# Finishing order of two matrix products and the way the output leaves, in a one-layer decoder step

**Profiler page.** One profiled execution on the slowest core, in us unless ns is written; L12 is line 12 of the kernel. 1 busy time (PEld: TensorE's weight loads), 2 busy tenths in 40 slices (PEclk: granted clock), 3 DMA queues, 4 the chain that ended last, 5 costly groups with the idle time before them and its releaser, 6 DMA issues.

```text
span 505.4 us, 9073 instructions; the slowest of 8 cores (503.8 to 505.4 us)
## 1 busy us (share of the span) xinstructions
PE 471.0 (93%) x3929; PEld 382.9 (76%) x3929; DVE 194.9 (39%) x514; ACT 131.1 (26%) x310; POOL 21.5 (4%) x15
## 2 busy tenths in 40 slices
PE   2599999999999999999999899999999999999991
PEld 1355696666666587888887777777999999999980
DVE  1111240249875000112025778784387212112252
ACT  1122560115162110010104555552051111111122
POOL 1000000109010000000000000000000000000000
PEclk9999999999999999999999999999999999999996
DMA  8999989551064040201103954440659999899803
GB/s 213 333 310 299 333 249 319 202 182 67 1 186 148 2 114 1 83 1 40 45 1 95 333 188 168 166 169 1 228 190 283 294 279 307 294 294 291 293 7 42
DMA packets 13576, 89.09 MB, mean 176 GB/s; under 512 B 1696, under 2 KB 2864, under 8 KB 3296
## 3 DMA queue, kind: packets, MB, share of 16 engines
q1 hardware_dynamic: 12672, 81.34, 49.9%
q0 software_dynamic: 864, 7.17, 4.7%
HBM read 87.12 MB, written 1.38 MB: 175 GB/s over the span
## 4 chain that ended last, share of the span: by engine, by line
PE 88%; DVE 4%; DMA 3%; ACT 1%; issue 1%; SPq 0%; DVEq 0%
PE ps L1241 17%; PE ps L1133 17%; PE ps L1386 16%; PE ps L1396 8%; PE ps L1067 6%; DMA area_k<-in_w_x 3%; PE ps L1364 3%; PE ps L1136 3%; PE ps L1261 2%; PE ps L1213 2%; PE ps L1048 2%; PE ps L1308 2%; PE ps L1282 2%; PE ps L1265 2%; PE ps L1115 1%; PE ps L1286 1%
## 5 line engine op out<-in xcount | busy, mean ns | idle before, releaser
L1241 PE MATMUL ps<-ring,area_h 128*128 128x256 f32 (+1 forms) x384 | 86.5, 383 | 1.1 <-ACT area_k L886 1.1
L1133 PE MATMUL ps<-area_h,ring 128*64 128x342 f32 (+1 forms) x768 | 85.0, 380 | 0.0
L1241 PEld LDWEIGHTS ps<-ring,area_h 128*128 128x128 f32 x384 | 71.9, 190 | 13.8 <-issue 1.9
L1133 PEld LDWEIGHTS ps<-area_h,ring 128*64 128x64 f32 x768 | 53.6, 136 | 29.4 <-issue 4.2
L1386 PE MATMUL ps<-area_k,ring 128*128 128x131 f32 (+1 forms) x640 | 73.4, 275 | 0.0
L1386 PEld LDWEIGHTS ps<-area_k,ring 128*128 128x128 f32 x640 | 72.6, 191 | 0.0
L1396 PE MATMUL ps<-area_h,ring 128*128 128x129 f32 x352 | 40.9, 275 | 0.0
L1396 PEld LDWEIGHTS ps<-area_h,ring 128*128 128x128 f32 x352 | 40.1, 192 | 0.0
L1067 PE MATMUL ps<-area_h,area_k 128*128 128x342 f32 x96 | 33.7, 496 | 4.4 <-DMA area_k<-in_w_x 3.0
L800 DVE TENSOR_SCALAR area_p<-area_v,vec 128x131 f32<-128x131 f32 x22 | 6.4, 289 | 70.6 <-ACT area_v L1009 70.4
L1067 PEld LDWEIGHTS ps<-area_h,area_k 128*128 128x128 f32 x96 | 18.7, 206 | 16.6 <-issue 7.5
(11 more groups left out here) (260 smaller groups left out, 589.3 us busy)
## 6 DMA issues: line engine op xcount, KB each, us to landing
ring<-in_w_up SPq DMA_DIRECT2D x22, 1024.0 KB, 6.7
ada_ring<-in_w_ada SPq DMA_DIRECT2D x12, 1024.0 KB, 12.1
area_h<-in_w_ada SPq DMA_DIRECT2D x12, 1024.0 KB, 6.3
ring<-in_w_down SPq DMA_DIRECT2D x11, 1024.0 KB, 6.6
area_h<-in_x SPq DMA_DIRECT2D x4, 1026.0 KB, 13.5
ring<-in_w_out SPq DMA_DIRECT2D x4, 1024.0 KB, 6.8
ring<-in_w_q SPq DMA_DIRECT2D x3, 1024.0 KB, 16.4
ring<-in_w_k SPq DMA_DIRECT2D x3, 1024.0 KB, 15.2
```

Source lines behind the costliest of these rows:

```text
L1133: last = mm(ps[j * HD:j * HD + HD, b + bank, off:off + cols], w[:, k, half + h * HD:half + h * HD + HD], hT[:, k, j * (HK - 1) + at:j * (H ...
L1241: last = mm(ps[:, n % 6, 0:v_cols(u)], hT[:, k, t * P:t * P + P], w[:, k], start=k == 0, stop=k == KT - 1)
```

**Starting point.**

| what | value |
| --- | --- |
| median of three runs | 507.12 us |
| profiled execution: its own time, span of its slowest core | 507.24 us, 505.4 us |
| spans of the eight cores | 503.8 to 505.4 us |
| mean granted clock of the cores | 0.99 |
| PE busy | 471.0 us, 93% of the span |
| DVE, ACT busy | 194.9 us (39%), 131.1 us (26%) |
| chain that ended last: PE, DVE, DMA, ACT | 88%, 4%, 3%, 1% |

**Computes.**

```python
def layer_norm(x, g, b):
    mu = xf.mean(-1, keepdims=True)
    var = jnp.square(xf - mu).mean(-1, keepdims=True)
    return (xf - mu) * lax.rsqrt(var + LN_EPS) * g + b

# decoder_layer, after the adaLN modulation and the three head groups (fox, sb, lru)
mix = jnp.concatenate([fox, sb, lru], axis=-1) @ w_out           # (T,1024) @ (1024,1024)
x = layer_norm(DN_ALPHA * x + g1 * mix, ln1_g, ln1_b)
h2 = x * (1 + sc2) + sh2
ua, ub = jnp.split(h2 @ w_up, 2, axis=-1)                        # (T,1024) @ (1024,5632)
uc, ffn_conv_new = causal_dwconv(ua, ffn_conv_prev, w_ffn_conv, b_ffn_conv)
ffn = (jax.nn.gelu(uc) * ub) @ w_down                            # (T,2816) @ (2816,1024)
x = layer_norm(DN_ALPHA * x + g2 * ffn, ln2_g, ln2_b)            # the output y
```

**Patch.** Four things are altered. The last down unit is done bank by bank (both weight halves for tiles 0 to 2, then 3 to 5, then 6 and 7) and signals after each bank. The last w_out unit does tile 6 over all of its inner tiles, signals, and then does tile 7, which moves to a PSUM bank of its own (bank 0, beside tile 0's place). ACT writes y tiles 0, 1, 2, 3, 4 and 6, and DVE only 5 and 7. The y tiles go to a buffer in which they lie without gaps, and leave in four transfers of two tiles.

```diff
+        y_buf = area_k[:, 0:KT * NY].rearrange("p (k n) -> p k n", k=KT)
...
         def out_bank(m):
-            b = min(m, KT - 2)
-            return ps[:, b, (m - b) * NO:(m - b) * NO + NO]
+            return ps[:, 0, NO:2 * NO] if m == KT - 1 else ps[:, m, 0:NO]
...
-            for m in range(KT):
-                sp.wait_ge((y_act, y_ready)[m % 2], m // 2 + 1)
-                sp.dma_start(o["y"][:, m], res[:, m, 0:NY]).then_inc(stored, 16)
-            sp.wait_ge(stored, 16 * KT)
+            for n, m in enumerate(pairs_of_tiles):
+                sp.wait_ge(y_act, (2, 4, 5, 6)[n])
+                if n >= 2:
+                    sp.wait_ge(y_ready, n - 1)
+                sp.dma_start(o["y"][:, m], y_buf[:, m]).then_inc(stored, 16)
+            sp.wait_ge(stored, 16 * len(pairs_of_tiles))
...
-            residual(lambda m: unit_done("out", m // 2), out_bank, 2 * KT, x_own, NQ)
+            residual(lambda m: (out_six, 1) if m == KT - 2 else unit_done("out", m // 2), out_bank, 2 * KT, x_own, NQ)
...
             for m in pairs_of_tiles:
                 normal(2, m)
                 k = m.stop - 1
-                v.tensor_scalar(res[:, k, 0:NY], cen[:, k, 0:NY], ...).then_inc(y_ready, 1)
+                if k < 5:
+                    continue
+                v.tensor_scalar(y_buf[:, k], cen[:, k, 0:NY], ...).then_inc(y_ready, 1)
...
-            for n, m in enumerate(pairs_of_tiles):
-                act.wait_ge(hat_ready, len(pairs_of_tiles) + n + 1)
-                k = m.start
-                a.activation(res[:, k, 0:NY], cen[:, k, 0:NY], ACT.Identity, ...).then_inc(y_act, 1)
+            for k in (0, 1, 2, 3, 4, 6):
+                act.wait_ge(hat_ready, len(pairs_of_tiles) + k // 2 + 1)
+                a.activation(y_buf[:, k], cen[:, k, 0:NY], ACT.Identity, ...).then_inc(y_act, 1)
...
-                for k in mix_order:
-                    if k == WT - 1:
-                        pe.wait_ge(fox_done, H // 2)
-                    for m in range(pair.start, pair.stop):
-                        last = mm(out_bank(m), w[...], mix[:, k], start=k == WT and m < KT - 1, stop=k == WT - 1, ...)
+                for tiles in ((range(6, 7), range(7, 8)) if g == KT // 2 - 1 else (range(pair.start, pair.stop),)):
+                    for k in mix_order:
+                        if k == WT - 1:
+                            pe.wait_ge(fox_done, H // 2)
+                        for m in tiles:
+                            last = mm(out_bank(m), w[...], mix[:, k], start=k == WT, stop=k == WT - 1, ...)
+                    if tiles.start == KT - 2 and len(tiles) == 1:
+                        last.then_inc(out_six, 1)
...
-                for k in range(2):
-                    p = 2 * g + k
-                    pe.wait_ge(gate_out, p + 1)
-                    for m in range(KT):
-                        last = mm(ps[:, m // 3, ...], w[...], gated[:, p], start=p == 0 and m % 3 == 0, stop=p == FT - 1, ...)
-                        if p == FT - 1 and (m % 3 == 2 or m == KT - 1):
-                            last.then_inc(down_done, 1)
-                if g < FT // 2 - 1:
-                    last.then_inc(w_used, 1)
+                ends = g == FT // 2 - 1
+                for tiles in ((range(3), range(3, 6), range(6, KT)) if ends else (range(KT),)):
+                    for k in range(2):
+                        p = 2 * g + k
+                        pe.wait_ge(gate_out, p + 1)
+                        for m in tiles:
+                            last = mm(ps[:, m // 3, ...], w[...], gated[:, p], start=p == 0 and m % 3 == 0, stop=p == FT - 1, ...)
+                    last.then_inc(down_done if ends else w_used, 1)
```

More of the change, by code:

```diff
@@ L233, in hybrid_core @@
                              "d_bc_mm", "d_zt", "d_exp", "d_tot", "d_tot_mm", "d_weights", "d_pv_mm", "d_pv_out", "d_pv_tr", "d_pair_ready", "d_done")]
+        out_six = sem("out_six")
         res_ready, mean_mm, cen_ready, sq_ready, var_mm, std_ready, hat_ready, h2_act, h2_ready = [
@@ L836, in _ @@
                 k = m.stop - 1
-                v.tensor_scalar(res[:, k, 0:NY], cen[:, k, 0:NY], v_of("ln2_g")[:, k:k + 1], v_of("ln2_b")[:, k:k + 1], ALU.mult, ALU.add).then_inc(y_ready, 1)
+                if k < 5:
+                    continue
+                v.tensor_scalar(y_buf[:, k], cen[:, k, 0:NY], v_of("ln2_g")[:, k:k + 1], v_of("ln2_b")[:, k:k + 1], ALU.mult, ALU.add).then_inc(y_ready, 1)
         @block.scalar
@@ L1023, in _ @@
             deviation(2)
-            for n, m in enumerate(pairs_of_tiles):
-                act.wait_ge(hat_ready, len(pairs_of_tiles) + n + 1)
-                k = m.start
-                a.activation(res[:, k, 0:NY], cen[:, k, 0:NY], ACT.Identity, scale=v_of("ln2_g")[:, k:k + 1], bias=v_of("ln2_b")[:, k:k + 1]).then_inc(y_act, 1)
+            for k in (0, 1, 2, 3, 4, 6):
+                act.wait_ge(hat_ready, len(pairs_of_tiles) + k // 2 + 1)
+                a.activation(y_buf[:, k], cen[:, k, 0:NY], ACT.Identity, scale=v_of("ln2_g")[:, k:k + 1], bias=v_of("ln2_b")[:, k:k + 1]).then_inc(y_act, 1)
         @block.tensor
@@ L1358, in _ @@
                     pe.wait_ge(late_mod, 1)
-                for k in mix_order:
-                    if k == WT - 1:
-                        pe.wait_ge(fox_done, H // 2)
-                    for m in range(pair.start, pair.stop):
-                        last = mm(out_bank(m), w[:, k, m % 2 * P:m % 2 * P + P], mix[:, k], start=k == WT and m < KT - 1, stop=k == WT - 1, skip_group_check=True)
+                for tiles in ((range(6, 7), range(7, 8)) if g == KT // 2 - 1 else (range(pair.start, pair.stop),)):
[3 more added lines that the diff above has]
+                        for m in tiles:
+                            last = mm(out_bank(m), w[:, k, m % 2 * P:m % 2 * P + P], mix[:, k], start=k == WT, stop=k == WT - 1, skip_group_check=True)
+                    if tiles.start == KT - 2 and len(tiles) == 1:
+                        last.then_inc(out_six, 1)
                 last.then_inc(w_used, 1)
@@ L1391, in down @@
                 begin("down", g)
-                for k in range(2):
-                    p = 2 * g + k
-                    pe.wait_ge(gate_out, p + 1)
-                    for m in range(KT):
-                        last = mm(ps[:, m // 3, m % 3 * NY:m % 3 * NY + NY], w[:, k, m * P:m * P + P], gated[:, p],
-                                  start=p == 0 and m % 3 == 0, stop=p == FT - 1, skip_group_check=True)
-                        if p == FT - 1 and (m % 3 == 2 or m == KT - 1):
-                            last.then_inc(down_done, 1)
-                if g < FT // 2 - 1:
-                    last.then_inc(w_used, 1)
+                ends = g == FT // 2 - 1
[4 more added lines that the diff above has]
+                        for m in tiles:
+                            last = mm(ps[:, m // 3, m % 3 * NY:m % 3 * NY + NY], w[:, k, m * P:m * P + P], gated[:, p],
+                                      start=p == 0 and m % 3 == 0, stop=p == FT - 1, skip_group_check=True)
+                    last.then_inc(down_done if ends else w_used, 1)
             up(0)
```

**Predicted.** PE bounds the kernel as a whole, but the change acts at joints where serial chains set the time. The terms 0.4 + 0.95 + 0.5 + 0.8 + 2.0 = 4.65 us, shaded slightly, gave 502.7 us, range 501.3 to 504.6 us.

**After the run.** The kernel now needs 0.83% less time.

| | kernel before | changed kernel |
| --- | --- | --- |
| median of eight runs | 506.96 us | 502.94 us (502.31 to 503.79) |
| ratio | 1 | 0.9917, 95% interval 0.9907 to 0.9928 |
| profiled execution: own time, span | 507.24 us, 505.4 us | 502.31 us, 500.5 us |
| spans of the eight cores | 503.8 to 505.4 us | 499.6 to 500.5 us |
| mean granted clock | 0.990 to 0.993 | 0.995 to 0.997 |

The change is faster by 0.83%, about 4.2 us. The last two experiments first ran while the kernel before itself took over 534 us; they were run again on another chip, where it took 505.72 us and not 507.51 us as beside the other experiments, and only these second runs are used.

The account below looks back on a forecast made before the run.

Parts of the forecast that it names:

- The last w_out unit: First joint: tile 6 completes about half a unit earlier, leaving only tile 7's half of 0.86 us behind: 0.4 us gained.
- The last down unit: Second joint: first bank signalled after 12 of 32 matmuls, not 22; residuals start 1.1 us earlier, counted as 0.95 us.
- The y tiles on ScalarE: Between the normalisations: two of DVE's 0.35 us y writes leave, bringing the last ACT y forward by 0.5 us.
- The queue of issues: At the end, four issues of 0.43 us no longer queue behind the ready tile: 0.8 us gained.
- The landing: Last issue to end, 5.6 us: half the transfers in flight and rows twice as long give about 2 us less.
- The strongest way to a slower kernel: PE clock near 0.98 instead of 0.99 over the ConvFFN's 120 us and landing doubled, giving 508.5 us; chance of slower 0.02.
- the 0.99 and 0.98 of the forecast: PE's granted clock over the 120 us of the ConvFFN: near 0.98 instead of 0.99 in the slower case.

Follow-up runs that it names:

- The last two experiments: Kernel before with only the dense buffer and four transfers: 0.9938; changed kernel with four 516-byte-row transfers and y tiles shared evenly: 0.9985.
- the other experiments: Changed kernel with eight transfers: 0.9974; with four transfers of short rows: 0.9993; with both products in old order: 0.9939; with y tiles shared evenly: 0.9900.

**Why the prediction was right.**

The forecast was 502.7 us, the time 502.94 us, inside the range of 501.3 to 504.6 us. The main cause of the gain of 4.2 us is the longer rows of the output transfers, 1,032 bytes in place of 516: the buffer without gaps and the four transfers alone, added to the kernel before, gave a ratio of 0.9938 (about 3.1 us), and the full change with the gaps put back into its buffer, so that its four transfers again carried 516-byte rows, gave 0.9993 in place of 0.9917, no gain.

- **The last w_out unit: 0.4 us forecast, 0.37 us found.** One of the last two residual tiles was to move inside the unit. Tile 6's residual now runs inside the unit, and only tile 7's 0.48 us of VectorE work is left behind it. From the unit's start to the first up matmul pass 7.70 and not 8.07 us.
- **The last down unit: 0.95 us forecast, 0.83 us found, for another reason.** The residuals were to start 1.1 us earlier, and do start 1.11 us earlier, counted from the 64 down matmuls. The forecast took VectorE's wait for the second bank as what would cut the gain. It is TensorE's own order: the sixteen matmuls of the means stand behind the whole unit. In the profile's chain of waits they took 2.64 us before, held up by residuals, and take 1.80 us after, 0.11 us each, with no wait. The difference of 0.84 us is all that an earlier residual could give. The line of the means in the chain before, and the chain after, in order of time:

```profile
488.42 2.64 PE ps L1340 x16
```

```profile
479.64 7.15 PE ps L1405 x64
486.78 1.80 PE ps L1344 x16
488.58 0.02 issue
488.61 0.44 DVE area_k L733
```

- **These two ends of products together** are worth about 1.1 us in time: with both products in their old order the change gave 0.9939 in place of 0.9917, intervals that overlap slightly.
- **The y tiles on ScalarE: 0.5 us forecast. The step is right up to the last tile and fails behind it.** Two writes taken from VectorE were to bring the last tile, and the end with it, forward. The last y tile is written 3.00 us after the first normalisation and not 3.52 us. But with the tiles shared evenly the kernel took 502.3 us, ratio 0.9900 against 0.9917 with overlapping intervals: the half microsecond is not seen at the end. Earlier tiles send the four transfers closer together (1.7 against 2.5 us from the first issue to the last), and in the profiled executions the time from the last issue to the end is then 4.08 and not 3.45 us. ScalarE has also become the engine in the chain there, with six writes in 2.48 us.
- **The queue of issues: 0.8 us forecast, 0.71 us found.** Four issues of 0.43 us were no longer to queue. The last of eight issues came 0.78 us after its tile; the last of four comes 0.07 us after.
- **The landing: 2 us forecast, 1.91 us found in the mean over the cores.** The forecast read the time from the last issue to the end on the slowest core, 5.6 us; on the slowest cores of the two executions it became 4.4 us, 1.2 us less. Two reasons were given, half the transfers and rows twice as long; only the rows hold. Four transfers of 516-byte rows took 8.4 us from the last issue to the end, more than the 6.0 us of the kernel before, whereas four of 1,032-byte rows took 4.1 us, with the same bytes. The Trainium skill, in "DMA: Bandwidth & Descriptors", section "Specifications", puts the least transfer for full rate at 512 bytes. If a row counts as such a transfer, rows of 516 bytes are above that; they cost the whole gain here, so the measurement decides.
- **The strongest way to a slower kernel did not come about.** It was a lower clock in the ConvFFN and a doubled landing. The ConvFFN stretch kept its length (111.16 and 111.15 us), with a granted clock of 1.00 (2.4 GHz) in both kernels, so the 0.99 and 0.98 of the forecast were no figures of that stretch, and the landing became shorter although each transfer carries twice the bytes. Nor does the forecast say what its 508.5 us is added up from: with 1.2 us for the clock, its terms give 508.0 us if the fastest landing of 2.3 us doubles and 510.1 us if the median of 4.4 us does.

That the time came out within 0.3 us of the forecast is in part luck. The 0.5 us of the y tiles and the 2 us of the landing are not independent terms as the sum had them: as far as single executions show, the closer transfers lengthened the landing again by about the half microsecond by which the last tile came earlier. With the tiles shared evenly the time from the last issue to the end was 2.5 us shorter than before (3.45 against 5.99 us in the mean), more than the 2 us of the forecast, and so the missing half microsecond of one term was made up by the other.

**What to carry to other kernels.**

At the end of a kernel that runs on all cores, count the rows that the last transfers write and make each row longer by laying neighbouring tiles side by side; halving the number of transfers alone was worth nothing here. When the work ahead of a burst of transfers is made faster, look at the landing too, as a closer burst can land later by as much as it was sent earlier (here 0.6 us later for 0.5 us, in one execution each). When an in-order engine has both the product and the sums that follow it, an earlier start of the step between them gains only until that engine has no wait left.

**What the runs showed of the hardware that was not expected.**

The time of a packet is not a property of its size. On the slowest cores, with 1,032-byte rows it was 53 ns in the full change, whose four transfers start within 1.6 us, and 44 to 45 ns where they start within 2.5 us (with the y tiles shared evenly, and with the transfers alone, on two chips); with 516-byte rows it was 55 ns in the kernel before, and 96 ns when the same rows were sent in four transfers within 1.8 us. At equal bytes, twice the rows never took less engine time in the slowest cores compared here.

Whether the eight cores hinder one another there was not isolated. One trace hints at it: with the y tiles shared evenly and long rows, core 0 sent first (from 492.7 us of its own span) and core 1 last (from 495.7 us), and their landings had medians of 1.8 and 2.0 us, while those of the other six, between them in time, had 2.7 to 3.2 us. Each span counts from its own core's start, so this order is not certain. With the transfers alone, on the other chip, the cores sent at times just as far apart (first transfers from 493.6 to 495.8 us), and all had landing medians of 1.8 to 2.4 us. The Trainium skill, in "DMA: Bandwidth & Descriptors", section "Latency and other measured facts", says that a lighter load on HBM gives a smaller fixed cost. The landing medians agree in direction, these 1.8 to 2.4 us with the transfers 2.5 us apart from first to last against 2.7 to 3.6 us in the full change with 1.7 us, if the chip does not make the difference; that HBM is where the load acts no run here shows.
